# Stick-breaking attention: the exponents of the weights summed on TensorE and read from PSUM by ScalarE

**Trace summary.** One profiled execution on the slowest core, in us unless ns is written; L12 is line 12 of the kernel. 1 busy time (PEld: TensorE's weight loads), 2 busy tenths in 40 slices (PEclk: granted clock), 3 DMA queues, 4 the chain that ended last, 5 costly groups with the idle time before them and its releaser, 6 DMA issues.

```text
span 2281.4 us, 35550 instructions
## 1 busy us (share of the span) xinstructions
PE 2247.8 (99%) x14641; PEld 2030.8 (89%) x14641; DVE 1887.5 (83%) x2064; ACT 1323.4 (58%) x1322; POOL 19.7 (1%) x42
## 2 busy tenths in 40 slices
PE   9999999999999999999999999999999999999998
PEld 9899999989999999999987888888888888888886
DVE  7886987898869969645776888999888988998897
ACT  6544443555444434533446567767777777777775
POOL 0000000000000000000020000000000000000000
PEclk9999999999999999999999999999999999999999
DMA  7353455533435454544450589999999999999997
GB/s 284 114 180 132 171 181 185 180 145 118 169 130 180 174 184 147 212 174 183 161 162 20 185 330 372 362 346 368 367 367 355 364 360 374 365 348 358 373 362 273
DMA packets 170800, 559.76 MB, mean 245 GB/s; under 512 B 9296, under 2 KB 9424, under 8 KB 134416
## 3 DMA queue, kind: packets, MB, share of 16 engines
q1 hardware_dynamic: 168048, 547.44, 65.6%
q10 hardware_dynamic: 1152, 6.50, 0.8%
q0 software_dynamic: 1440, 3.54, 0.6%
HBM read 552.86 MB, written 1.05 MB: 243 GB/s over the span
## 4 chain that ended last, share of the span: by engine, by line
PE 93%; DVE 4%; ACT 1%; issue 1%; DMA 0%; POOL 0%; ACTq 0%; SPq 0%; DVEq 0%
PE ps L1192 14%; PE ps L1190 14%; PE ps L1191 14%; PE ps L1184 13%; PE ps L1186 13%; PE ps L1185 13%; PE ps L1397 2%; PE ps L1669 1%; DVE wlo L2025 1%; PE ps L1842 1%; PE ps L1500 1%; PE ps L1419 1%; PE ps L1478 1%; PE ps L1455 1%; DVE x L2183 0%
## 5 line engine op out<-in xcount | busy, mean ns | idle before, releaser
L2025 DVE TENSOR_TENSOR wlo<-raw,whi 128x2048 fp32r<-128x2048 f32 x513 | 1170.6, 2288 | 215.1 <-ACT whi L668 158.6
L668 ACT ACTIVATE whi<-raw 128x2048 fp32r<-128x2048 f32 x513 | 982.4, 1916 | 505.2 <-PE ps L1186 272.3
L1184 PE MATMUL ps<-hh,whi 128*128 128x256 f32 x1888 | 538.3, 285 | 4.9 <-DVE hl L2137 1.9
L1185 PE MATMUL ps<-hl,whi 128*128 128x256 f32 x1888 | 534.2, 283 | 0.0
L1186 PE MATMUL ps<-hh,wlo 128*128 128x256 f32 x1888 | 534.2, 283 | 0.0
L1190 PE MATMUL ps<-whi,hh 128*128 128x512 f32 x960 | 383.6, 400 | 0.0
L1192 PE MATMUL ps<-wlo,hh 128*128 128x512 f32 x960 | 375.8, 391 | 0.0
L1191 PE MATMUL ps<-whi,hl 128*128 128x512 f32 x960 | 374.7, 390 | 0.0
L1184 PEld LDWEIGHTS ps<-hh,whi 128*128 128x128 f32 x1888 | 362.2, 192 | 7.4 <-issue 6.0
L1185 PEld LDWEIGHTS ps<-hl,whi 128*128 128x128 f32 x1888 | 362.2, 192 | 0.2
L1186 PEld LDWEIGHTS ps<-hh,wlo 128*128 128x128 f32 x1888 | 362.2, 192 | 0.0
(11 more groups left out here) (386 smaller groups left out, 2565.5 us busy)
## 6 DMA issues: line engine op xcount, KB each, us to landing
raw<-stream SPq DMA_DIRECT2D x519, 1024.0 KB, 5.5
work<-w_in ACTq DMA_DIRECT2D x1, 2240.0 KB, 9.7
stage<-stage_consts ACTq DMA_DIRECT2D x4, 512.0 KB, 4.2
work<-mem_in ACTq DMA_DIRECT2D x2, 1024.0 KB, 4.9
rope_far<-work POOLq DMA_DIRECT2D x20, 64.0 KB, 4.2
x<-x_in SPq DMA_DIRECT2D x1, 1024.0 KB, 5.0
out<-x SPq DMA_DIRECT2D x4, 256.0 KB, 2.3
work<-work POOLq DMA_DIRECT2D x4, 160.0 KB, 3.2
```

What stands on the lines that cost most here:

```text
L668: nc.scalar.activation(whi[hi_at(g, odd)][:, :], raw[g % RAWS][:, :], ACT.Copy).then_inc(hi_ready, 1)
L1184: mm(out_ap, hi_w, hi_x, start=start, stop=False, **kw)
L1185: mm(out_ap, hi_w, lo_x, start=False, stop=False, **kw)
L2025: V.tensor_tensor(wlo[g % RAWS][:, :], raw[g % RAWS][:, :], whi[hi_at(g, odd)][:, :].bitcast(F32), ALU.subtract).then_inc(lo_ready[g % RAW ...
```

**Starting point.**

| what | value |
|---|---|
| time, median of three runs | 2284.78 us |
| the profiled execution: its time | 2283.18 us |
| the profiled execution: span of the trace | 2281.4 us |
| TensorE (PE) busy | 2247.8 us, 99% |
| VectorE (DVE) busy | 1887.5 us, 83% |
| ScalarE (ACT) busy | 1323.4 us, 58% |
| chain that ended last | PE 93%, DVE 4%, ACT 1% |
| granted TensorE clock, mean | 0.996 |

**Task.**

```python
def stick_breaking_attention(q, k, v):
    for n in range(S // SB_BLOCK):
        z = jnp.einsum('bqhd,bkhd->bhqk', q[:, t0:t1], k[:, :t1]) * (HEAD_DIM ** -0.5)
        causal = jnp.arange(t1)[None, :] < (t0 + jnp.arange(SB_BLOCK))[:, None]
        log_fail = jnp.where(causal, -jax.nn.softplus(z), 0.0)
        log_after = lax.cumsum(log_fail, axis=3, reverse=True) - log_fail
        a = jnp.where(causal, jnp.exp(jax.nn.log_sigmoid(z) + log_after), 0.0)
        outs.append(jnp.einsum('bhqk,bkhd->bqhd', a, v[:, :t1]))
```

**Patch.** Minus the triangle and minus the ones are made once in SBUF by two VectorE instructions, and a rounded copy of the 384 mask columns by a third. For each pair, TensorE now accumulates into the two banks the negative running sums, the mask (through the identity) and the scores over again, and ScalarE takes the exponential straight from PSUM. VectorE's subtraction is gone, with its semaphore: TensorE waits for the exponentials (`a_ready`) where it waited for the subtraction (`d_ready`). On ScalarE the exponential of pair u comes in step u of the softmax, behind that step's exponentials and ahead of its copy of transposed probabilities; before, it came in step 1 + u, last.

```diff
--- before.py
+++ after.py
@@ -145,6 +145,7 @@
         hg_d0 = over("hg_d0", "ahi", 2048, skip=2048)
         hg_d1 = over("hg_d1", "ahi", 2048, skip=4096)
         mask_r = over("mask_r", "stage", 512, F32R)
+        sb_mask_r = over("sb_mask_r", "stage", 384, F32R, skip=512)
         few_r = over("few_r", "work", 12288, F32R)
         ident_r = over("ident_r", "const", P, F32R)
         rope_tmp = over("rope_tmp", "alo", 4 * BLK)
@@ -258,7 +259,6 @@
         soft_ready = sem("soft_ready")
         sp_ready = sem("sp_ready")
         cs_ready = sem("cs_ready")
-        d_ready = sem("d_ready")
         a_ready = sem("a_ready")
         sb_pv_done = sem("sb_pv_done")
 
@@ -409,6 +409,7 @@
         SB_KEPT = BLK + P
         SB_T = [sb_t[:, 2 * SB_KEPT * i:2 * SB_KEPT * (i + 1)] for i in range(2)] + [Wc(4608 + 2 * SB_KEPT * i, 2 * SB_KEPT) for i in range(2)]
         SB_Z = [sb_z[:, 2 * SB_KEPT * i:2 * SB_KEPT * (i + 1)] for i in range(4)]
+        NEGATIVE = W(14)
         by_head = lambda t: t.rearrange("p (h c) -> p h c", h=2)
         in_banks = lambda: banks(6).rearrange("p (h c) -> p h c", h=2)[:, :, 0:SB_KEPT]
 
@@ -758,7 +759,7 @@
                                                accum_out=small[:, s0 + 4 + h:s0 + 5 + h])
                 ins.then_inc(exp_done, 1)
 
-            def softmax_act(kind, u0, between=None):
+            def softmax_act(kind, u0, between=None, early=None):
                 if between is not None:
                     between[-1]()
                 us = units(kind)
@@ -766,6 +767,8 @@
                     if step < len(us):
                         nk = P * key_tiles(kind, us[step][1])
                         exponentials(kind, u0 + step, nk, scores_of(kind, u0 + step, nk))
+                    if early is not None and step in early:
+                        early[step]()
                     if step >= 2:
                         u = u0 + step - 2
                         nk = P * key_tiles(kind, us[step - 2][1])
@@ -925,11 +928,11 @@
                 nc.scalar.activation(SB_T[u], SB_T[u], ACT.Ln, bias=1.0).then_inc(soft_ready, 1)
 
             def sb_weights(u):
-                act.wait_ge(d_ready, u + 1)
-                nc.scalar.activation(SB_T[u], SB_Z[u], ACT.Exp).then_inc(a_ready, 1)
+                act.wait_ge(cs_ready, u + 1)
+                nc.scalar.activation(by_head(SB_T[u]), in_banks(), ACT.Exp).then_inc(a_ready, 1)
 
             split_phase("ab_in", {3: swa_rstd, 4: sines, **{5 + u: lambda u=u: sb_small(u) for u in range(3)}})
-            softmax_act("swa", SWA_U, {-1: lambda: sb_small(3), **{1 + u: lambda u=u: sb_weights(u) for u in range(4)}})
+            softmax_act("swa", SWA_U, {-1: lambda: sb_small(3)}, {u: lambda u=u: sb_weights(u) for u in range(4)})
             xa_act(0, "ab_out")
             rms_act(3)
 
@@ -1600,20 +1603,26 @@
                 pe.wait_ge(sp_ready, u + 1)
                 if u == 0:
                     pe.wait_ge(z_masked, 4)
+                    pe.wait_ge(mask_rounded, 2)
                 else:
-                    pe.wait_ge(d_ready, u)
+                    pe.wait_ge(a_ready, u)
                 for h in range(2):
+                    rows = slice(64 * h, 64 * h + 64)
                     lo_t, hi_t = SB_T[u][:, h * SB_KEPT:h * SB_KEPT + BLK], SB_T[u][:, h * SB_KEPT + BLK:(h + 1) * SB_KEPT]
-                    mm(ps[:, 6 + h, 0:BLK], C("ge"), lo_t, start=True, stop=False, skip_group_check=True)
-                    mm(ps[:, 6 + h, P:BLK], C("ones"), hi_t, start=False, stop=True, skip_group_check=True)
-                    last = mm(ps[:, 6 + h, BLK:SB_KEPT], C("ge"), hi_t, start=False, stop=True, skip_group_check=True)
+                    mm(ps[:, 6 + h, 0:BLK], NEGATIVE[:, 0:P], lo_t, start=True, stop=False, skip_group_check=True)
+                    mm(ps[:, 6 + h, P:BLK], NEGATIVE[:, P:2 * P], hi_t, start=False, stop=False, skip_group_check=True)
+                    mm(ps[:, 6 + h, BLK:SB_KEPT], NEGATIVE[:, 0:P], hi_t, start=False, stop=False, skip_group_check=True)
+                    mm(ps[:, 6 + h, 0:SB_KEPT], ident_r[:, :], sb_mask_r[:, :], start=False, stop=False, skip_group_check=True)
+                    for kt in range(2):
+                        last = mm(ps[:, 6 + h, kt * 256:kt * P + 256], W(10 + u)[rows, kt * P:(kt + 1) * P],
+                                  W(6 + u)[rows, kt * P:BLK], start=False, stop=kt == 1, skip_group_check=True)
                 last.then_inc(cs_ready, 1)
 
             def sb_products(u):
 
                 pe.wait_ge(a_ready, u + 1)
                 if u < 2:
-                    pe.wait_ge(d_ready, 4)
+                    pe.wait_ge(a_ready, 4)
                 else:
                     pe.wait_ge(o_drained, breaking_drained(u - 2))
                 for h in range(2):
@@ -1786,7 +1795,7 @@
                                                          5: compressed, 6: compressed_half_turn, 7: compressed_scores,
                                                          8: compressed_turns})
             pe.wait_ge(nsa_roped, 6)
-            pe.wait_ge(mask_rounded, 2)
+            pe.wait_ge(mask_rounded, 3)
             pe.wait_ge(cmp_ready, 1)
             pe.wait_ge(keys_swapped, 64)
 
@@ -2496,7 +2505,8 @@
             def round_attention_mask():
 
                 round_mask(1)
-                step(V.tensor_copy(stage[:, 512 + BLK:512 + SB_KEPT], stage[:, 1024 - P:1024]))
+                link(V.tensor_copy(stage[:, 512 + BLK:512 + SB_KEPT], stage[:, 1024 - P:1024]))
+                V.tensor_copy(sb_mask_r[:, :], stage[:, 512:512 + SB_KEPT]).then_inc(mask_rounded, 1)
                 step(V.tensor_scalar(small[:, 632:640], R("sinks", 0, 8), -1.0, None, ALU.mult))
                 sync()
 
@@ -2544,22 +2554,24 @@
 
             def sb_masked(u):
                 dve.wait_ge(z_ready, u + 1)
-                V.tensor_tensor(by_head(SB_Z[u]), in_banks(), stage[:, 512:512 + SB_KEPT].unsqueeze(1).to_broadcast([P, 2, SB_KEPT]),
+                V.tensor_tensor(by_head(SB_Z[u]), in_banks(), sb_mask_r[:, :].bitcast(F32).unsqueeze(1).to_broadcast([P, 2, SB_KEPT]),
                                 ALU.add).then_inc(z_masked, 1)
 
             def sb_soft(u):
                 dve.wait_ge(soft_ready, u + 1)
                 V.scalar_tensor_tensor(out=SB_T[u], in0=SB_Z[u], scalar=0.0, in1=SB_T[u], op0=ALU.max, op1=ALU.add).then_inc(sp_ready, 1)
 
-            def sb_left(u):
-                dve.wait_ge(cs_ready, u + 1)
-                V.tensor_tensor(by_head(SB_Z[u]), by_head(SB_Z[u]), in_banks(), ALU.subtract).then_inc(d_ready, 1)
+            def negative_ones():
+                dve.wait_ge(sines_ready, 1)
+                step(V.tensor_scalar(NEGATIVE[:, 0:P], C("ge"), -1.0, None, ALU.mult))
+                step(V.tensor_scalar(NEGATIVE[:, P:2 * P], C("ones"), -1.0, None, ALU.mult))
 
             def after_ab_drain(s):
                 if s >= 5:
                     sb_masked(s - 5)
                 if s == 6:
                     swa_rope()
+                    negative_ones()
                 if s >= 7:
                     sb_soft(s - 7)
 
@@ -2568,7 +2580,6 @@
             def beside_sliding(st):
                 if st < 2:
                     sb_soft(st + 2)
-                sb_left(st)
 
             softmax_dve("swa", SWA_U, SWA_O, lambda g: (2 * g, 2), {st: lambda st=st: beside_sliding(st) for st in range(4)})
             xa(0, "ab_out")
```

**Effect.** Slower: a run takes 0.61% more time than it did.

The changed kernel took 2303.5 us, the median of three runs (2299.69 to 2304.48), against 2284.78 us before: slower by 0.6%. The ratio is 1.0061 with a 95% interval of 1.0038 to 1.0083, that is 8.7 to 19.0 us. The profiled execution took 2299.69 us, with a span of 2297.8 us where before had 2281.4.

A forecast was written before the change was run, and what follows sets the result against it. TensorE's order was taken to set the stage's end, with TensorE busy 11.59 of 12.50 us. The terms 6.6 + 2.2 + 0.4 - 1.9 gave 7.3 us more, so 2292.0 us, range 2287.8 to 2295.0.

The forecast's parts named there:

- The added products: TensorE, sums stage: scores again and two masks for each pair, about 1.65 us a pair, 6.6 us in all.
- The price by columns: TensorE, each pair: scores 0.43 us for 256 columns, half that for 128; two masks of 384 columns 0.35 us.
- the step that the scores of the two heads no longer overlap: TensorE: each head's scores stand alone between full-height products, about 1.3 us a pair; eight overlapping passes took 0.89.
- The wait: TensorE before first value products: last exponential comes 3.3 us after the transposes instead of 1.1, 2.2 us more.
- The negated constants: VectorE chain ahead of the running sums: negating the two constants adds about 0.4 us, an estimate.
- What was given back: TensorE in the stage: some 1.9 us of its waits return, the subtractions' among them.
- mostly hidden: VectorE, sums stage: the four subtractions it loses are mostly hidden behind TensorE's work.
- The delay did stay: Output projection behind the stage: dense on TensorE, so the delay should stay to the end.
- The case for no slowdown: Stage: overlapping scores and waits filled by the exponential leave about 2 us, time 2287 us; chance of same 0.19.
- its first condition: TensorE, no-slowdown case: the repeated scores overlap as they did before, 0.89 us a pair.

**Why the prediction was wrong.**

The direction was right, the size was not: 7.3 us were forecast (2292.0 us, range 2287.8 to 2295.0), and the time rose by 18.7 us in the medians, to 2303.5. The main cause of the rise is TensorE's added work: mask and scores multiplied once more into the same banks lengthened each pair of heads from 1.75 to 4.19 us, 9.7 us over four pairs on the engine that sets the stage's end. The second is the place of the last exponential on ScalarE, which left TensorE idle for 3.4 us and so at half its clock for the products behind. The stage from the first running sum to the output projection grew from 23.75 to 36.56 us. With the products left out and the last exponential moved ahead it took 24.32 us, with the products alone left out 27.68, with the exponential alone moved 32.09.

- **The added products were mis-sized**: forecast 6.6 us, measured 9.7. The price by columns was right, and so was the step that the scores of the two heads no longer overlap. What it lacked are two pauses of about 0.19 us for each head, where TensorE goes from full-height weights (128 rows) to half-height ones (64 rows, the scores) and back: 16 pauses, 3 us. With the same products grouped so that the height changes once each way for a pair, a pair took 3.14 us. The pause stood in the trace before, too, at the sliding-window scores, which are half-height behind full-height masks (start and length in us on TensorE):

```profile
79.06 0.71 PE L1415 MATMUL ps<-mask_r,ident_r 128*128 128x512 f32 x2
79.70 1.14 PE L1419 MATMUL ps<-work 64*128 64x256 f32 x8
```

From the start of the two masks to the start of the scores it is 0.64 us, where the forecast priced two such masks at 0.47. The Trainium skill, TensorEngine Tiling (Array Packing), section Key Properties, says that changing the tiling mode drains TensorE; the runs agree and put about 0.19 us on each change.

- **A term was missing: the clock.** The forecast counted the longer wait for the last exponential but not what comes behind it. While TensorE stood from 92.5 to 95.9 us the granted clock fell to 0.50 (1.2 GHz), and eight products that take 0.88 us took 1.56. With zeros multiplied through the same wait the clock stayed at 1.00 (2.4 GHz), the products began at the same moment and took 0.88 us, and the stage was 2.5 us shorter. The Trainium skill, TensorE: Matmul & The Clock Gate, section What's actually happening, describes a clock that is low by default and released by activity, with these two levels; the runs agree. The price of such a wait is not fixed: from the first product with the values to the output projection it was 11.23 us in the changed kernel and 8.71 with the zeros, but 10.28 with the added products left out and 10.27 with them grouped, behind waits just as long. There the fall cost 1.6 us and not 2.5.

- **The wait was right**: 2.2 us more were forecast, from the copy of the transposed probabilities, the last softmax unit's exponentials and the exponential itself; it grew from 1.16 to 3.39 us.

- **The negated constants were nearly right**: 0.4 us forecast. VectorE's chain ran 0.15 us late ahead of the two instructions and 0.42 us late behind them, so 0.27 us are theirs, and the first running sum began 0.36 us later.

- **What was given back came out near, partly by luck**: 1.9 us of TensorE's waits were forecast, but the stretch that they were read from, 70 to 82.5 us, shows TensorE idle for only 0.91 us, and the longest wait for a subtraction (1.16 us) was already counted in the 2.2 us of the wait. Measured: 9.7 + 2.5 + 2.2 = 14.4 us of costs, 12.8 us of growth, so 1.6 us came back. Of these 0.7 us lay between the sums, most of it a wait for a subtraction (0.60 us), and 0.9 behind the first products, most of it a wait for VectorE's drains (0.63 us), which the forecast did not look at. VectorE lost 3.8 us of subtractions, mostly hidden, as forecast.

- **The delay did stay, as forecast, and more came on top.** At the projection it was 13.2 us, and so it was up to 900 us of the span. Later the profiled execution gained and lost steps of up to 1.6 us where the granted clock differed, 3.2 us net, in work that the change does not touch. Such steps came and went in the other runs: with the products grouped by kind there was none above 0.5 us but the one near 915 us, and the kernel before itself took up to 2292.72 us. Whether the shift makes them likelier is not settled, so the cause of what the 18.7 us hold beyond 13.2 stays open. The interval of the ratio, 8.7 to 19.0 us, holds the 13.2 us that the stage explains; they alone give 2298.0 us, outside the range too.

- **The case for no slowdown failed on its first condition**: it let the repeated scores overlap as they had, 0.9 us a pair. In the order of the change each head's scores stand between full-height products and took 0.85 us a head. Only with both heads' scores together did the pair's come back to 0.86 us. It also let the late exponential fill waits that were there already; the wait grew by 2.2 us instead.

**What to carry to other kernels.**

Moving arithmetic onto the engine that is already 93% busy in the stage pays only if it shortens the chain there: 3.8 us of subtractions, most of them off the path, were saved for 9.7 us of products on it. Price an added product by its neighbours as well as its columns: where the height of the weights changes, compare the starts of neighbouring products across such a change, and group products by height. When an order makes TensorE wait some us longer, look up what the granted clock did behind waits of that length, and add a range for it: here one wait cost 1.6 to 2.5 us more in what followed.

**What the runs showed of the hardware that was not expected.**

- A change between 128-row and 64-row weights on TensorE cost about 0.19 us each way, and scores of two heads on different row halves took 0.86 us together, 1.7 us when other products stood between (the change behind them included, once and twice).
- Idle spells of 3.4 us before the first products brought the granted clock to 0.50 in three of three kernels that had one there and were not kept busy (the changed kernel, products left out, products grouped). At that level the eight transposes took 1.97 us and not 1.09 in the first two; in the third, where the fall came a little later, 1.50 us.
